# A two-layer block on one core: the V projection moved ahead of the Q projections, and two weight subtractions moved to GpSimd

## The edit

The V slab (`C2`) is multiplied fifth, ahead of the four Q slabs, so that the last slab is the last four heads of Q. The steps of the Q blocks' rotary and transpose work move accordingly; those of the last block stand at t = 37, behind the last slab, at the head of `c_pe`, `c_act` and `c_dve`. The two quarters of `c_out` that were split in the last round of `c_in` are split elsewhere: ScalarE does its part at the head of `c_act`, and the subtraction is done by GpSimd, which had only two small loads in this stage; VectorE waits for GpSimd's result at the end of `c_dve`.

```diff
-    c_slabs = [(C3 + j * C_W, C_W) for j in range(3)] + [(C1, W)] + [(j * W, W) for j in range(4)] + [(C2, W)]
+    c_slabs = [(C3 + j * C_W, C_W) for j in range(3)] + [(C1, W), (C2, W)] + [(j * W, W) for j in range(4)]
@@
-    qk_blocks = [(3, 17, 29, 4), (4, 21, 30, 6), (5, 25, 32, 4), (6, 29, 33, 6), (7, 33, 35, 4)]
+    qk_blocks = [(3, 17, 29, 4), (5, 25, 30, 6), (6, 29, 32, 4), (7, 33, 35, 6), (8, 37, 37, 4)]
@@ c_in_side
             for q in (0, 1):
-                fn(eng, s + 1, q, c_slabs[i + 1][1] if i + 1 < N_C else W)
+                if i + 1 < N_C:
+                    fn(eng, s + 1, q, c_slabs[i + 1][1])
@@ c_pool
+        pool.wait_ge(lo_ready, 4 * base["c_out"])
+        prologue(split_lo, pool, "c_out")
@@ c_pe
+        c_side_pe(pe, 4 * N_C + 1)
         pe.wait_ge(sem("qc_out"), 2 * len(qk_blocks))
         pe.wait_ge(sem("ev_c_in"), N_C)
@@ c_act
+        prologue(split_hi, act, "c_out")
+        c_side_act(act, 4 * N_C + 1)
@@ c_dve, at its head and at its end
+        c_side_dve(dve, link, 4 * N_C + 1)
...
+        dve.wait_ge(lo_ready, 4 * base["c_out"] + 2)
```

## The computation

```python
def mixer_c(u, pos, w_in, w_out, idx_k_g, idx_k_b, topk):
    z = u @ w_in                       # columns: q 2048, k 512, v 512, qi 1024, ki 64, wi 16
    q, k, v, qi, ki, wi = jnp.split(z, [c1, c2, c3, c4, c5], axis=-1)
    q = partial_rope(q.reshape(B, T, C_HEADS, C_HEAD_DIM), pos)
    k = partial_rope(k.reshape(B, T, C_KV_HEADS, C_HEAD_DIM), pos)
    v = v.reshape(B, T, C_KV_HEADS, C_HEAD_DIM)
    qi = partial_rope(qi.reshape(B, T, IDX_HEADS, IDX_DIM), pos)
    ki = partial_rope(layer_norm(ki, idx_k_g, idx_k_b)[:, :, None, :], pos)[:, :, 0]
    ...
    # per query: score = sum_h relu(qi . ki) * wi, causal; the 64 best keys are kept
    # softmax(q . k * scale) over the kept keys, times v
    return o @ w_out
```

## Where the time went without the edit

| | |
|---|---|
| median of 3 runs | 2614.39 us (2608.87 to 2615.84) |
| the profiled execution | 2608.87 us, span in the profile 2607.1 us |
| TensorE matmul busy | 2515.8 us (96%) |
| VectorE busy | 1420.2 us (54%) |
| ScalarE busy | 1081.4 us (41%) |
| GpSimd busy | 163.8 us (6%) |
| chain that ended last | PE 94%, DVE 3%, ACT 2% |
| granted TensorE clock, mean | 0.983 |

### Profiler output for the unedited kernel

One profiled execution on the slowest core, in us unless ns is written; L12 is line 12 of the kernel. 1 busy time (PEld: TensorE's weight loads), 2 busy tenths in 40 slices (PEclk: granted clock), 3 DMA queues, 4 the chain that ended last, 5 costly groups with the idle time before them and its releaser, 6 DMA issues.

```text
span 2607.1 us, 33360 instructions
## 1 busy us (share of the span) xinstructions
PE 2515.8 (96%) x14359; PEld 2083.8 (80%) x14359; DVE 1420.2 (54%) x1483; ACT 1081.4 (41%) x1169; POOL 163.8 (6%) x179
## 2 busy tenths in 40 slices
PE   7999989889999999999998999989999999999997
PEld 6888769778888888888777977778888888888875
DVE  5556764655544545454555667645544544545554
ACT  5445420444434334344444444544434334334442
POOL 3001244000000000000100000000000000000100
PEclk9999999999999999999999999999999999999999
DMA  7556502356565565555543655255555565565543
GB/s 249 182 182 209 173 26 81 129 166 217 191 193 182 189 194 186 189 191 189 195 149 123 196 174 164 93 183 198 188 192 186 193 193 184 187 194 182 194 164 106
DMA packets 224825, 453.33 MB, mean 174 GB/s; under 512 B 7833, under 2 KB 16343, under 8 KB 223403
## 3 DMA queue, kind: packets, MB, share of 16 engines
q1 hardware_dynamic: 218816, 430.11, 51.2%
q0 software_dynamic: 3648, 17.54, 2.1%
q10 hardware_dynamic: 2219, 3.59, 0.5%
HBM read 445.52 MB, written 2.10 MB: 172 GB/s over the span
## 4 chain that ended last, share of the span: by engine, by line
PE 94%; DVE 3%; ACT 2%; issue 1%; DMA 0%; ACTq 0%; SPq 0%; DVEq 0%
PE psum L294 28%; PE psum L296 28%; PE psum L295 28%; PE psum L602 1%; PE psum L717 1%; PE psum L318 1%; PE psum L1510 1%; PE psum L1491 1%; PE psum L1506 1%; ACT junk L386 1%; DVE wlo L276 0%; PE psum L848 0%; PE psum L850 0%; PE psum L849 0%; ACT whi L271 0%
## 5 line engine op out<-in xcount | busy, mean ns | idle before, releaser
L276 DVE TENSOR_TENSOR wlo<-raw,whi 128x2048 fp32r<-128x2048 f32 (+1 forms) x408 | 938.8, 2307 | 774.2 <-ACT whi L271 773.8
L271 ACT ACTIVATE whi<-raw 128x2048 fp32r<-128x2048 f32 (+1 forms) x408 | 774.0, 1902 | 799.6 <-DMA raw<-in_w_mlp_down 334.2
L294 PE MATMUL psum<-whi,uTh 128*128 128x512 f32 (+2 forms) x2176 | 855.6, 393 | 10.2 <-DVE uTl L342 7.2
L296 PE MATMUL psum<-whi,uTl 128*128 128x512 f32 (+2 forms) x2176 | 844.8, 388 | 0.0
L295 PE MATMUL psum<-wlo,uTh 128*128 128x512 f32 (+2 forms) x2176 | 844.4, 388 | 0.0
L294 PEld LDWEIGHTS psum<-whi,uTh 128*128 128x128 f32 x2176 | 411.4, 189 | 97.8 <-DVE uTl L342 8.8
L296 PEld LDWEIGHTS psum<-whi,uTl 128*128 128x128 f32 x2176 | 410.9, 189 | 82.3
L295 PEld LDWEIGHTS psum<-wlo,uTh 128*128 128x128 f32 x2176 | 411.4, 189 | 80.4 <-issue 1.7
L294 PE MATMUL psum<-whi,hTh 128*128 128x512 f32 x1024 | 399.9, 390 | 0.0
L296 PE MATMUL psum<-whi,hTl 128*128 128x512 f32 x1024 | 398.6, 389 | 0.0
L295 PE MATMUL psum<-wlo,hTh 128*128 128x512 f32 x1024 | 398.4, 389 | 0.0
(11 more groups left out here) (353 smaller groups left out, 1421.2 us busy)
## 6 DMA issues: line engine op xcount, KB each, us to landing
raw<-in_w_mlp_up SPq DMA_DIRECT2D x128, 1024.0 KB, 5.5
raw<-in_w_mlp_down SPq DMA_DIRECT2D x128, 1024.0 KB, 5.1
raw<-in_ab_w_in SPq DMA_DIRECT2D x48, 1024.0 KB, 5.3
raw<-in_w_ple_gate SPq DMA_DIRECT2D x32, 1024.0 KB, 5.1
raw<-in_c_w_in SPq DMA_DIRECT2D x24, 1024.0 KB, 5.3
raw<-in_ab_w_out SPq DMA_DIRECT2D x16, 1024.0 KB, 5.1
raw<-in_c_w_out SPq DMA_DIRECT2D x16, 1024.0 KB, 5.1
raw<-in_c_w_in SPq DMA_DIRECT2D x12, 736.0 KB, 4.5
```

Source lines behind the costliest of these rows:

```text
L271: act.activation(whi[:, q, :, 0:n], raw[:, q, :, 0:n], ACT.Copy).then_inc(hi_ready, 1)
L276: dve.tensor_tensor(wlo[:, q, :, 0:n], raw[:, q, :, 0:n], whi[:, q, :, 0:n].bitcast(F32), ALU.subtract).then_inc(lo_ready, 1)
L294: pe.matmul(o, xh, hi, start=(q == 0 and k == 0), stop=False)
L296: last = pe.matmul(o, xl, hi, start=False, stop=(q == 3 and k == 3))
```

## On the chip

Change in run time: +0.51%.

The changed kernel takes 2626.12 us (median of 5 runs, 2623.77 to 2627.78) against 2614.27 us of the kernel before (2608.87 to 2615.84). The ratio is 1.0051, with a 95% interval of 1.0037 to 1.0066: slower by 10 to 17 us. By the two medians it is 11.9 us. The profiled execution took 2622.82 us, its span is 2621.1 us, 14.0 us longer than the span before.

What follows compares the result with a forecast made beforehand. TensorE was taken to set the time where the change acts, with the attention paced by VectorE; 5.1 us for the exposed path plus 4.2 us for held VectorE gave 9.3 us more, 2623.7 us, range 2617 to 2633 us.

Steps and rivals of the forecast that it cites:

- the exposed chain: Between last slab and attention: the last Q block's rotary step (3.1 us), copies (1.7 us) and handing over (0.2 us), 5.0 us.
- the held VectorE: Rotary step's end and first attention units: GpSimd's two subtractions, 10 us, stall VectorE for a third to half, some 4 us.
- A long idle of TensorE could lower its clock.: At TensorE's wait before the attention: a lower clock would add a few microseconds; not in the sum.
- The attention, paced by VectorE, loses by it as well.: First units of attention: VectorE sets their pace, so stalls by GpSimd cost time there too, within the some 4 us.
- ScalarE's two splits fit under the rotary step.: Behind the last eviction: two splits of 1.92 us on ScalarE, hidden by rotary step and transposes, add about 0.1 us.
- TensorE gets no projection time back.: In the projection of stage C: TensorE was not starved and every slab stays, so no gain.
- VectorE's relief: Ahead of the attention: less VectorE work could let slabs run closer, at best about 2612 us; faster 0.04, same 0.36.

## Review

### Why the prediction was right in its sign and range, and too small in both terms of its sum

The forecast was 9.3 us more, 2623.7 us, within 2617 to 2633; measured were 2626.12 us, 11.9 us more by the medians, 14.0 us between the two profiled executions. The right causes were named, and both of the terms that were added up fell short: the exposed chain by 0.7 us, the held VectorE by 4.2 us. The range was wide enough to cover that. The main cause of the slowdown is that GpSimd's two subtractions hold VectorE at two operations of the last rotary step, for 8.37 of the 14.0 us, while TensorE and the whole attention wait for that step. With those subtractions back on VectorE and ScalarE's part back in the last round, in the same new order of the slabs, the kernel took 2616.15 us, a ratio of 1.0019 (1.0008 to 1.0030) instead of 1.0051 (1.0037 to 1.0066). With everything of the change kept, and GpSimd only made to wait until the rotary step was done, that step took 3.1 us again, so it is GpSimd's work that holds it, and not ScalarE's. The rest is the new order: the last Q block's chain now stands between the last slab and the attention.

Point by point:

- *The last Q block's rotary step, transposes and copies come onto the path, 5.0 us.* Right in kind. With the new order alone the way from the last eviction to the first score was 7.09 us, against 1.41 before: 5.68 us. The rotary step took 3.1 us as read; from its end to the first score it took 2.70 us where the rows gave 1.7 from the transposes to the end of the copies.
- *A long idle of TensorE could lower its clock.* It did, though the sum held nothing for it: the granted clock was 0.50 (1.2 GHz) from 1624 to 1640 us of the changed kernel's span, and the eight transposes took 1.97 us instead of 1.04. That 0.93 us is nearly the whole 1.0 us between 2.70 and 1.7. The attention was longer by 0.45 us; its first twelve score matmuls took 2.96 us instead of 1.91. The Trainium skill, "TensorE: Matmul & The Clock Gate", Part 1, has two levels for this clock, 1.2 and 2.4 GHz, with the lower one after idling; the trace agrees, with 1.00 before the idle and 0.50 in it. With the order alone 4.47 us of waiting for the rotary step were enough for the low clock.
- *The moved subtractions hold VectorE, 4.2 us in the sum, a third to a half of 10 us.* This term was mis-sized: it measured 8.37 us. GpSimd was busy for less than estimated (8.99 us), but 93% of it was lost, not a third to a half. The row used for it had shown the right thing: a subtraction of VectorE that began 0.9 us before a GpSimd operation ended took 0.74 us longer, so it stood for most of the overlap. The discount to a third or a half stood there without a reason, beside the remark that the rotary step has the same kind of operation: each of its twelve operations reads two tensors in SBUF, and each waits for the one before. When GpSimd started within it, the next operation waited until GpSimd's was over, though alone it takes 0.23 us. GpSimd's second subtraction followed its first without delay (4.49 and 4.54 us, starting at 1624.2 and 1628.7): one rotary operation ended at the seam, at 1628.81, and the next was held again.
- The Trainium skill, "SBUF — State Buffer", "Who interferes with whom", states this: VectorE and GpSimd share a pair of ports, the one that comes first has it for its whole instruction, and a VectorE operation with two SBUF inputs is stopped by a GpSimd operation that reads SBUF. The trace agrees: 4.41 and 4.42 us instead of 0.23, each ending with one of the subtractions.
- *The attention, paced by VectorE, loses by it as well.* Not in the changed kernel: GpSimd was done at 1633.18 us, before the first score at 1636.49, because the rotary step had been held that long. With GpSimd started only after the rotary step the kernel still took 1.0040 (1.0027 to 1.0053) of the time before: then one negation of two numbers per partition was held 4.04 us in the first unit, and the attention was 5.46 us longer than in the kernel before.
- *ScalarE's two splits fit under the rotary step.* Right: with GpSimd made to wait but the splits still there, the way from the last eviction to the first score was 7.14 us, against 7.09 with the splits where they had been.
- *TensorE gets no projection time back.* Nearly: the projection from first to last eviction was 1.0 us shorter, because the last block's eight transposes (1.03 us) had left it. VectorE's relief brought nothing more: with the old order of the slabs and only the splits moved, the projection took 177.70 us, against 177.77.

Sum from the two traces: 0.41 us ahead of the stage, 1.01 less in the projection, 14.10 more up to the first score (8.37 held, 3.09 rotary step, 2.70 from its end to the first score, less 0.06 from the eviction's start to what follows it), 0.45 in the attention and 0.05 behind it: 14.0 us, which is the difference of the spans.

One thing stays open. With the new order alone the profiled execution was 4.8 us longer ahead of the whole stage (1448.63 us against 1443.81) and 3.5 us shorter behind the attention (947.27 against 950.81), though the code of both stretches is the same. In the first 10 us of the output projection the granted clock was 1.00 there, and 0.94 and 0.72 in its two halves in the kernel before; from 450 to 500 us of the span it was 0.84 against 0.94. So a part of both is the clock; what set the clock apart was not tried. The total of one kernel against another carries this, and the stretches inside the stage do not.

### What to carry to other kernels

Before work is moved to an idle GpSimd, look at what VectorE does at that moment. Here every held VectorE operation waited until the running GpSimd subtraction of 4.5 us was over, so the price is what is left of GpSimd's operation and has nothing to do with the 0.17 to 0.23 us that VectorE's own would take. A chain of small dependent operations on the critical path is then the wrong neighbour: each of two subtractions held one of its operations for nearly all of its 4.5 us. Let the last slab of a projection be the one that needs the least work after it (here V, evicted in 1.3 us), since whatever the next stage still needs from it stands bare between the two stages, and TensorE's clock may fall in that gap, as it did here (1.00 to 0.50).

### What the runs showed of the hardware beyond what was expected

- A `tensor_scalar` on 128x2 numbers in SBUF, 0.17 us alone, took 3.30 to 4.21 us beside GpSimd's subtractions, while a reciprocal on 128x2 (0.15 us), reductions (0.40 to 0.42 us) and operations with their first operand in PSUM (0.41 to 0.42 us) took what they take alone. The Trainium skill, "SBUF — State Buffer", "Who interferes with whom", names `tensor_scalar` among the operations that can take the shared pair and the reduction among those that never do on this chip; the rows agree, down to two elements.
- GpSimd took 8.99 us for two subtractions of 2048 columns, 4.5 us each, where VectorE takes 2.29; scaling GpSimd's 512-column row had given 5.1.
- In all three kernels in which GpSimd subtracted, its own time stayed between 8.97 and 8.99 us: it was VectorE alone that waited.
